# Sums of squares of the first RMSNorm taken per token from a token-major copy of x

## The diff under test

Before, ScalarE squares each tile of 128 features, VectorE adds the eight squares, TensorE takes the mean over the partitions with a matrix of 1/1024 (all rows get the same sum, so a row of factors lies on every partition) and makes the column form with thin products; ScalarE takes roots and VectorE reciprocals of both.

After, x is loaded a second time with tokens on the partitions (7 tiles of up to 128 tokens by 1,024 features). ScalarE squares a tile in place and sums along it in the same instruction, giving one number for each token. Root and reciprocal are taken of these columns alone. TensorE spreads them to all partitions by multiplying a column, broadcast, with the identity, and ScalarE copies the result from PSUM. The own and sample tiles are loaded ahead of the halo, and the halo's token tiles behind weight unit 9, in memory that V and the attention weights take later.

```diff
@@ -187,9 +187,7 @@
         at = region("k_room", [P, 2, 2, HALO + OWN])
         start = at[0]
         kp = place(at, "kp", [P, 2, 2, HALO + OWN], F32R)
-        at = [start]
-        sqx = place(at, "sqx", [P, 2, C_U])
-        sqsum = place(at, "sqsum", [P, NT])
+        xt_own = place([start], "xt_own", [P, 3, D])
         f_hi = place([start], "f_hi", [P, KD, W], F32R)
 
         at = region("q_room", [P, 2, 2, OWN], [P, 2, 2, OWN], [P, 6, OWN])
@@ -202,11 +200,16 @@
         xu = sb("xu", [P, KD, NU])
         kT = sb("kT", [P, 2, NT])
         qT = sb("qT", [P, W])
-        v = sb("v", [P, VT, AW])
+        start = region("v_room", [P, VT, AW])[0]
+        v = place([start], "v", [P, VT, AW])
+        xt_halo = place([start], "xt_halo", [P, 3, D])
         comb = sb("comb", [P, 2, 2, BAND])
         rstd = sb("rstd", [P, NT])
-        rcol = sb("rcol", [P, 2 * VT])
-        probs = sb("probs", [P, 2, BAND])
+        rcol = sb("rcol", [P, VT])
+        sumsq = sb("sumsq", [P, VT])
+        start = region("probs_room", [P, 2, BAND])[0]
+        probs = place([start], "probs", [P, 2, BAND])
+        xt_s = place([start], "xt_s", [P, D])
         tmp = sb("tmp", [P, 3, NU])
         cst = sb("cst", [P, C_ALL])
         ident = sb("ident", [P, P])
@@ -338,13 +339,17 @@
             for i in range(1, 4):
                 sp.dma_start(xu[:, 2 * i:2 * i + 2, :], x_u[:, 2 * i:2 * i + 2, :]).then_inc(xu_in[i], 16)
             loads(1, 3)
+            sp.dma_start(xt_own[:, :, :], x_t[:, 3:6, :]).then_inc(xt_in[0], 16)
+            sp.dma_start(xt_s[0:DEC, :], x_t[0:DEC, 6, :]).then_inc(xt_in[1], 16)
             sp.dma_start(xh[:, 0:2, :], x_h[:, 0:2, :]).then_inc(xh_in[0], 16)
             load(3)
             sp.dma_start(xh[:, 2:4, :], x_h[:, 2:4, :]).then_inc(xh_in[1], 16)
             load(4)
             for i in range(2, 4):
                 sp.dma_start(xh[:, 2 * i:2 * i + 2, :], x_h[:, 2 * i:2 * i + 2, :]).then_inc(xh_in[i], 16)
-            loads(SLOTS, W_QK + 1)
+            loads(SLOTS, W_V + 2)
+            sp.dma_start(xt_halo[:, :, :], x_t[:, 0:3, :]).then_inc(xt_in[2], 16)
+            loads(W_V + 2, W_QK + 1)
             load_bias(0)
             load_bias(1)
             sp.wait_ge(u_whole, FT)
@@ -445,6 +450,14 @@
                 return last
 
 
+            def spread_roots(t0, t1):
+
+                for t in range(t0, t1):
+                    n = P if t < VT - 1 else DEC
+                    last = pe.matmul(bank(7)[:, (t - t0) * P:(t - t0) * P + n], rcol[0:n, t:t + 1].to_broadcast([n, P]),
+                                     ident[0:n, 0:n], start=True, stop=True)
+                return last
+
             pe.wait_ge(setup, 2)
             for i in range(WARM):
                 pe.matmul(bank(6)[:, 0:P], ones_d[:, :], ident[:, :], start=True, stop=True)
@@ -458,13 +471,12 @@
 
                 if j == 7:
 
-                    pe.wait_ge(roots, 1)
+                    pe.wait_ge(rstd_ready, 1)
                 project(W_U + j, bank(j)[:, 0:NU], lambda k: a_hi[:, k, C_U:NT], lambda k: a_lo[:, k, C_U:NT],
                         range(KD), ready=split_ready if j == 0 else None).then_inc(unit_done, 1)
-                if j == 1:
-
-                    pe.wait_ge(sq_added, KD)
-                    pe.matmul(bank(7)[:, 0:NU], ones_d[:, :], sqsum[:, C_U:NT], start=True, stop=True).then_inc(sums_u, 1)
+                if j == 2:
+                    pe.wait_ge(rcol_ready, 1)
+                    spread_roots(3, VT).then_inc(spread, 1)
 
 
             for s in range(4):
@@ -490,23 +502,18 @@
                         last.then_inc(unit_done, 1)
                     elif s == 3:
                         last.then_inc(v_done, 1)
-                if s == 0:
+                if s == 2:
 
                     pe.wait_ge(a_scaled, FT)
-                    pe.wait_ge(sq_added, 2 * KD)
-                    pe.matmul(bank(7)[:, 0:C_U], ones_d[:, :], sqsum[:, 0:C_U], start=True, stop=True)
-                    for t in range(VT):
-                        n = P if t < VT - 1 else DEC
-                        last = pe.matmul(bank(7)[0:n, R0 + 2 * t:R0 + 2 * t + 2], sqsum[:, t * P:t * P + n],
-                                         ones_d[:, 0:2], start=True, stop=True)
-                    last.then_inc(sums_h, 1)
+                    pe.wait_ge(rcol_ready, 2)
+                    spread_roots(0, 3).then_inc(spread, 1)
 
             def run(r):
 
                 n, i, c0, c1, out = run_of(r)
                 if r == 0:
 
-                    pe.wait_ge(roots, 3)
+                    pe.wait_ge(rstd_ready, 2)
                 elif r <= 3:
 
                     pe.wait_ge(v_ready, r)
@@ -726,14 +733,16 @@
                 act.activation(a_hi[:, k, c0:c1], src[:, k, :], ACT.Copy,
                                scale=cst[:, C_GMIX + k:C_GMIX + k + 1]).then_inc(ah_hi if halo else au_hi, 1)
 
-            def square(k, halo):
-                src, m = (xh, C_U) if halo else (xu, NU)
-                n = KD * halo + k
-                if n >= 2:
-
-                    act.wait_ge(sq_added, n - 1)
-                act.activation(sqx[:, n % 2, 0:m], src[:, k, :], ACT.Square).then_inc(squared, 1)
-
+            def token_squares(t):
+
+                m = P if t < VT - 1 else DEC
+                src = xt_halo[:, t, :] if t < 3 else xt_own[:, t - 3, :] if t < 6 else xt_s[0:DEC, :]
+                act.wait_ge(xt_in[2 if t < 3 else 0 if t < 6 else 1], 16)
+                act.activation(src, src, ACT.Square, accum_out=sumsq[0:m, t:t + 1]).then_inc(squared, 1)
+
+            def root(t0, t1, m):
+                act.activation(rcol[0:m, t0:t1], sumsq[0:m, t0:t1], ACT.Sqrt, scale=1.0 / D,
+                               bias=RMS_EPS).then_inc(rooted, 1)
 
             act.wait_ge(setup, 2)
             act.activation(stats[:, 0, 0:1], ident[:, 0:1], ACT.Sqrt)
@@ -741,13 +750,14 @@
             highs(0, 1)
             for k in range(KD):
                 split_high(k, 0)
-            for k in range(KD):
-                square(k, 0)
-                if k == 1:
+                if k == 3:
                     highs(1, 2)
             highs(2, 3)
-            act.wait_ge(sums_u, 1)
-            act.activation(rstd[:, C_U:NT], bank(7)[:, 0:NU], ACT.Sqrt, bias=RMS_EPS).then_inc(roots, 1)
+            for t in range(3, VT):
+                token_squares(t)
+            act.wait_ge(squared, 4)
+            root(3, 6, P)
+            root(6, 7, DEC)
 
             def gate(c):
 
@@ -762,38 +772,38 @@
                 else:
                     act.wait_ge(unit_done, W_QK)
                 act.activation(v[0:m, i, :], bank(i)[0:m, :], ACT.Copy,
-                               scale=rcol[0:m, 2 * i:2 * i + 1]).then_inc(v_ready, 1)
+                               scale=rcol[0:m, i:i + 1]).then_inc(v_ready, 1)
 
             for k in range(0, 4):
                 split_high(k, 1)
-                square(k, 1)
                 if k in (0, 2):
                     highs(3 + k // 2, 4 + k // 2)
+            act.wait_ge(spread, 1)
+            act.activation(rstd[:, 3 * P:NT], bank(7)[:, 0:NT - 3 * P], ACT.Copy).then_inc(rstd_ready, 1)
             gate(0)
             highs(5, 6)
             for k in range(4, 7):
                 split_high(k, 1)
-                square(k, 1)
                 if k == 5:
                     highs(6, 7)
             highs(7, 8)
             gate(1)
             highs(8, 9)
             split_high(7, 1)
-            square(7, 1)
             highs(9, 10)
             gate(2)
-            highs(10, W_QK)
+            highs(10, 11)
             gate(3)
-
-            act.wait_ge(sums_h, 1)
-            act.activation(rstd[:, 0:C_U], bank(7)[:, 0:C_U], ACT.Sqrt, bias=RMS_EPS).then_inc(roots, 1)
-            act.activation(rcol[0:DEC, 2 * VT - 2:2 * VT], bank(7)[0:DEC, R0 + 2 * VT - 2:R0 + 2 * VT],
-                           ACT.Sqrt, bias=RMS_EPS)
-            act.activation(rcol[:, 0:2 * VT - 2], bank(7)[:, R0:R0 + 2 * VT - 2], ACT.Sqrt,
-                           bias=RMS_EPS).then_inc(roots, 1)
-            highs(W_QK, W_QK + 3)
-            act.wait_ge(rcol_ready, 1)
+            for t in range(3):
+                token_squares(t)
+            highs(11, W_QK)
+            act.wait_ge(squared, 7)
+            root(0, 3, P)
+
+            highs(W_QK, W_QK + 1)
+            act.wait_ge(spread, 2)
+            act.activation(rstd[:, 0:3 * P], bank(7)[:, 0:3 * P], ACT.Copy).then_inc(rstd_ready, 1)
+            highs(W_QK + 1, W_QK + 3)
             for i in range(VT):
                 evacuate_v(i)
             highs(W_QK + 3, W_QK + 4)
@@ -958,17 +968,6 @@
                                          in1=a_hi[:, k, c0:c1].bitcast(F32), op0=ALU.mult,
                                          op1=ALU.subtract).then_inc(ah_lo if halo else au_lo, 1)
 
-            def add_squares(k, halo):
-                c0, c1 = (0, C_U) if halo else (C_U, NT)
-                n = KD * halo + k
```

(38 more changed lines are left out.)

## What the kernel has to compute

```python
def rmsnorm(x, g):
    y = x * lax.rsqrt(jnp.mean(x * x, axis=-1, keepdims=True) + RMS_EPS)
    return y * g
...
z = rmsnorm(x, g_mix) @ w_in
q, k, v, u = jnp.split(z, [ATTN_WIDTH, 2 * ATTN_WIDTH, 3 * ATTN_WIDTH], axis=-1)
a, g = jnp.split(u, 2, axis=-1)
u = a * jax.nn.sigmoid(g)                  # then causal depthwise conv of 31 taps, LayerNorm, swish
```

## Where the time went without the edit

| | |
|---|---|
| time, median of 3 runs | 462.19 us (461.22 to 464.17) |
| profiled execution | 462.17 us, span of its slowest core 460.4 us |
| spans of the cores | 452.2 to 460.4 us, granted clock 0.933 to 0.958 |
| busy TensorE | 400.7 us (87%) |
| busy VectorE | 284.9 us (62%) |
| busy ScalarE | 214.8 us (47%) |
| busy GpSimd | 89.5 us (19%) |
| moved by DMA | 64.08 MB, mean 139 GB/s |

### Profiler output for the unedited kernel

How to read it: one execution, slowest core, us unless ns; L and a number is a source line. 1 busy time by engine, 2 the same in 40 slices (tenths; PEclk the granted TensorE clock), 3 DMA queues, 4 the chain that set the end, 5 groups by cost and what they waited for, 6 DMA issues and landing times.

```text
span 460.4 us, 7185 instructions; the slowest of 8 cores (452.2 to 460.4 us)
## 1 busy us (share of the span) xinstructions
PE 400.7 (87%) x2869; PEld 373.6 (81%) x2869; DVE 284.9 (62%) x547; ACT 214.8 (47%) x350; POOL 89.5 (19%) x48
## 2 busy tenths in 40 slices
PE   5999899950379989898998899999999999999970
PEld 4989677750378878857797899999999999999960
DVE  1899996999978877625159544444444444454442
ACT  4785311500365766634237555555555555454420
POOL 1000000000000000000006244444444444444411
PEclk9899979995598999999998899999999999999995
DMA  8963461230042433291064456566666656666506
GB/s 216 314 225 127 127 72 47 53 132 0 0 103 87 133 103 112 70 253 43 0 187 139 133 184 182 180 184 184 184 186 184 184 184 189 193 197 209 175 0 93
DMA packets 19704, 64.08 MB, mean 139 GB/s; under 512 B 3092, under 2 KB 4756, under 8 KB 19416
## 3 DMA queue, kind: packets, MB, share of 16 engines
q1 hardware_dynamic: 19400, 63.36, 48.2%
q10 hardware_dynamic: 272, 0.27, 0.4%
HBM read 61.42 MB, written 2.45 MB: 139 GB/s over the span
## 4 chain that ended last, share of the span: by engine, by line
PE 62%; DVE 20%; ACT 7%; issue 5%; DMA 4%; DVEq 0%; SPq 0%; ACTq 0%
DVE y L1007 9%; PE s_psum L439 8%; PE s_psum L440 8%; PE s_psum L444 8%; PE a_psum L444 4%; PE a_psum L440 4%; PE a_psum L439 4%; PE o_psum L582 4%; DMA w_raw<-w_units 4%; PE r_psum L444 3%; ACT w_hi L716 2%; DVE w_lo L949 2%; PE r_psum L439 2%; PE r_psum L440 2%; PE s_psum L566 2%
## 5 line engine op out<-in xcount | busy, mean ns | idle before, releaser
L409 POOL TENSOR_TENSOR w_lo<-w_raw,w_hi 128x1024 fp32r<-128x1024 f32 x35 | 85.7, 2447 | 350.6 <-ACT w_hi L716 350.6
L716 ACT ACTIVATE w_hi<-w_raw 128x1024 fp32r<-128x1024 f32 x96 | 101.4, 1058 | 62.1 <-DMA w_raw<-w_units 60.9
L949 DVE TENSOR_TENSOR w_lo<-w_raw,w_hi 128x1024 fp32r<-128x1024 f32 x61 | 76.5, 1257 | 37.1 <-ACT w_hi L716 37.1
L1007 DVE SCALAR_TENSOR_TENSOR y<-u,cst,y 128x290 f32<-128x290 f32 x120 | 54.8, 515 | 1.1
L439 PE MATMUL s_psum<-f_hi,w_hi 128*128 128x260 f32 x168 | 41.0, 282 | 0.0
L440 PE MATMUL s_psum<-f_lo,w_hi 128*128 128x260 f32 x168 | 41.0, 282 | 0.0
L439 PEld LDWEIGHTS s_psum<-f_hi,w_hi 128*128 128x128 f32 x168 | 31.6, 188 | 0.0
L440 PEld LDWEIGHTS s_psum<-f_lo,w_hi 128*128 128x128 f32 x168 | 31.6, 188 | 0.0
L439 PE MATMUL a_psum<-f_hi,w_hi 128*128 128x260 f32 x96 | 23.9, 286 | 0.0
L444 PE MATMUL s_psum<-f_hi,w_lo 128*128 128x260 f32 x168 | 23.5, 282 | 0.0
L582 PE MATMUL o_psum<-pT,v 128*64 128x256 f32 (+1 forms) x96 | 20.2, 362 | 3.8 <-DVE oa_lo L1130 3.0
(11 more groups left out here) (280 smaller groups left out, 1068.2 us busy)
## 6 DMA issues: line engine op xcount, KB each, us to landing
w_raw<-w_units SPq DMA_DIRECT2D x96, 512.0 KB, 4.4
comb<-band_bias SPq DMA_DIRECT2D x8, 640.0 KB, 5.4
xh<-x_h SPq DMA_DIRECT2D x4, 482.0 KB, 13.8
xu<-x_u SPq DMA_DIRECT2D x4, 318.0 KB, 6.9
ckT<-cache_kT SPq DMA_DIRECT2D x1, 1024.0 KB, 7.3
cv<-cache_v SPq DMA_DIRECT2D x1, 1024.0 KB, 11.0
y_out<-xu SPq DMA_DIRECT2D x3, 260.0 KB
k_out<-kT SPq DMA_DIRECT2D x4, 130.0 KB, 3.0
```

The costliest lines, as they stand in the source:

```text
L409: pool.tensor_tensor(w_lo[:, n % SLOTS, :], w_raw[:, n % SLOTS, :], w_hi[:, n % SLOTS, :].bitcast(F32), ALU.subtract).then_inc(lo_done["po ...
L716: act.activation(w_hi[:, n % SLOTS, :], w_raw[:, n % SLOTS, :], ACT.Copy).then_inc(hi_done, 1)
L949: dve.tensor_tensor(w_lo[:, n % SLOTS, :], w_raw[:, n % SLOTS, :], w_hi[:, n % SLOTS, :].bitcast(F32), ALU.subtract).then_inc(lo_done["dve ...
L1007: dve.scalar_tensor_tensor(out=y[:, c, :], in0=u[:, c, t:t + YW], scalar=w, in1=y[:, c, :], op0=ALU.mult, op1=ALU.add).then_inc(tap_done, 1)
```

## Measured

Slower: a run takes 0.82% more time than it did.

The kernel after took 465.53 us (median of 12 runs, 463.92 to 469.21) beside 462.29 us for the kernel before (12 runs); the ratio is 1.0082, 95% interval 1.0052 to 1.0111. It is slower by 0.8%, where 1.5% faster was forecast. Every ratio here is taken over undisturbed executions run beside each other (those in which no half of the chip's cores ran at a lower granted clock and some per cent longer), so it is not quite the quotient of the medians beside it, which are over all. The profiled execution took 468.96 us, span of its slowest core (core 7) 466.8 us.

A forecast was written before the change was run, and what follows sets the result against it. VectorE's convolution taps were taken as the bound, starting when TensorE frees a weight slot. TensorE's 7.5 us saved less 0.5 us added gave 7.0 us: 462.2 to 455.2 us, range 451 to 460.

The forecast's parts named there:

- VectorE's taps set the end of this part: From 77.10 to 118 us VectorE's convolution taps run without a gap, so the stretch ends earlier only if it starts earlier.
- What counts is how early TensorE frees the slot of unit 14: Taps start behind a weight unit whose load (70.61 us, 4.15 us) waits for a slot TensorE frees after V's second quarter.
- TensorE's way gets shorter by 7.5 us of pauses and products, and longer by 0.5: Before the slot is freed, TensorE loses four things, 7.5 us; spreading the first four tiles' factors adds an estimated 0.5 us.
- the pause: TensorE's idle 1.94 us in front of the halo means, waiting for VectorE's last gate product, was to go.
- the means: TensorE's mean products for the halo, 1.08 us, were to go.
- the thin products: TensorE's 14 thin products, 1.64 us, were to go.
- the slow stretch: Behind TensorE's idle time, some 15 matmuls at 0.43 in place of 0.24 us were to speed up, saving 2.9 us.
- ScalarE's trade is nearly even: ScalarE trades eight narrow squares for four 1,024-wide ones, at nearly even cost.
- The strongest way to the other side: 1.70 MB loaded ahead of halo and weight unit 3, 5.5 us; if all stalls TensorE, 463.6 us; mostly hidden expected.
- The gain of 7.0 us: Sum of TensorE's savings less the added spread products: 462.2 to about 455.2 us.

## Review

### Why the prediction was wrong

The change made the kernel slower, 465.53 us against 462.29 us, ratio 1.0082. The loss comes from the restart, the moment at which VectorE has the low part of weight unit 14 and goes on with 88 convolution taps: it came later, at 78.7 to 82.9 us on the eight cores against 75.3 to 77.1 us. Two waits stand in a row ahead of it, and either one, without the other, left nearly the whole loss.

The first is the place of the second spread, which carries the halo's factors, in ScalarE's list. TensorE makes the spread after the third quarter of V, ScalarE waits for it until 75 to 77 us, and the high parts of weight units 13 and 14, which VectorE needs, stand behind that wait. With the second load of x left out (ScalarE squared as many elements of the x already there) and all else in its place, the kernel took 464.7 us, ratio 1.0074, ScalarE idle 21.32 us in front of the copy and VectorE 7.92 us behind it, with both weight units there. So this wait alone is enough for the loss.

The second is the load of unit 14 behind the output stores, which comes last on the two cores that ended last (13.97 us from issue to landing on the slowest, where it took 4.15 us before). With the copy put behind the two high parts, and nothing else changed, the kernel still took 465.45 us, ratio 1.0064, and in its traced execution, one of the quicker ones at 461.98 us, that load came last on three cores; its usual, slower executions are not traced. With the copy put there and the output stores behind the loads of units 13 and 14, it took 461.04 us, ratio 0.9990: the loss was gone. How much the stores' edit gives by itself wasn't tried.

Point by point:

- **VectorE's taps set the end of this part.** Right: they run without a gap from the restart on in every trace, and LayerNorm's first sum moved with it, from 122.0 to 126.8 us on the slowest core.
- **What counts is how early TensorE frees the slot of unit 14.** This is the step that failed. On the slowest core TensorE freed the memory for unit 14 (its slot) at 65.6 us instead of 70.6, and the restart moved from 77.1 to 81.9 us. The forecast carried the way from slot to taps (a load of 4.15 us, high part, low part, 6.5 us in all) over unchanged from the trace before; it measured 16.3 us. It didn't ask what the changed program puts into the same lists. The diff moves the halo's sums from behind the first quarter of V to behind the third and puts a wait for them ahead of two weight units; the moved load competes with stores that went out at 62.2 us instead of 56.2, and took 13.97 us.
- **TensorE's way gets shorter by 7.5 us of pauses and products, and longer by 0.5.** Right in its terms: the pause, the means, the thin products and the slow stretch are gone (granted clock 1.00 from 54 to 77 us, where it was 0.85), and the spread of the own and sample tokens' factors took 1.00 us in the chain against 0.55 for the mean it replaces. Missed was a new stall: the high part of unit 1 now stands after the fourth split of x, ScalarE waits there 2.90 us for its load, and TensorE is through with its first unit at 20.2 us instead of 17.0. At unit 14's slot TensorE was 5.0 us earlier, not 7.0.
- **ScalarE's trade is nearly even.** Its sum is (215.1 against 214.8 us busy), but the forecast looked at the own and sample tokens alone. The three squares of halo tokens, 3.1 us, stand ahead of the high part of unit 11, and VectorE waited 4.61 us for it. With the copy and the stores moved as above and the high part of unit 1 put back behind all splits, putting these squares behind unit 11 took the ratio from 0.9963 to 0.9907.
- **The strongest way to the other side is the load of 1.70 MB ahead of the halo, worth 463.6 us if it all reached TensorE.** The time was 2 us above that, for another reason. Without any second load the loss stayed (1.0074), and with all of it and four places moved (copy, stores, unit 1, halo squares) the kernel took 456.47 us, ratio 0.9907. The forecast put the halo's token tiles (1.57 MB, loaded ahead of unit 10) at nothing. They weren't: ScalarE waited for unit 10, 3.9 to 5.2 us on five cores, the stores went out late behind that, and on none of the cores was there such a wait with the second load left out.
- **The gain of 7.0 us.** It was there to be had for the most part: with the four places moved, 0.9907 is 4.3 us of 462.3. That 4.3 of 7.0 us came out doesn't confirm the forecast's sum, as that kernel also moves places which the sum did not weigh. The work removed was real; the order of the lists gave it back.

The Trainium skill's "Trainium Architecture — The Big Picture", section "Inside one NeuronCore", says that each engine has its own instruction stream and meets the others only at semaphores. The traces agree, and show what a wait in such a stream holds back: with the second load of x left out, two high parts whose weights were there ran off at once after 21.32 us of idling.

### What to carry to other kernels

When a change moves a producer later, look at what stands behind its consumer's wait in that engine's list, before summing what the engines save: here a copy of 0.49 us, needed by nobody for some time, held two weight units and through them the taps. If an engine's busy time falls and the time doesn't, read the restart of the bounding engine on every core: here it was alike within 1.2 us where a place in a list held it and no load was late, and lay 4.2 us apart where loads were late on some cores. And test an obstacle together with the next one behind it: here the removal of one of two that stood in a row showed nearly nothing in the time (1.0064 where it had been 1.0082).

### What the runs showed that was not expected

- The output stores and cache copies slow a weight load in either order. Behind them the load of 512 KB took 13.97 us on core 7 of the kernel after, and 10.6 us (unit 13) in the kernel before; with them issued just after it, in the kernel before, it arrived at 78.8 us on core 1, some 7 us after it went out; with them drained it took 4.15 us. From 68 to 72 us of the kernel after, at 66 GB/s for a DMA share of 0.74, it is pieces of 4,096 and 7,680 bytes that pass slowly, and why isn't known. In the kernel before, merely to move the stores behind the loads cost 0.46% (0.16 to 0.75%).
- The scatter between cores vanished without the second load of x: restarts at 79.0 to 80.2 us, spans at 460.3 to 462.5 us, against 78.7 to 82.9 and 457.2 to 466.8 us with it. The load made cores unlike and the slowest restart 2.7 us later in these two executions, and still the ratios of the two kernels, 1.0082 and 1.0074, can't be told apart.
- The time follows the restart of the middle cores, not that of the latest. The median restart of the eight cores lay at 76.6 us in the kernel before and at 80.2 us in the kernel after. It lay at 79.6 us without the second load, at 72.1 us with the four places moved and at 75.0 us with three of them (halo squares left), and at 79.2 us in the kernel before with its stores moved. That is 3.6, 3.0, -4.5, -1.6 and 2.6 us from the first, where the ratios give 3.8, 3.4, -4.3, -1.7 and 2.1 us. With the copy alone moved it lay at 76.6 us, and that traced execution took 461.98 us, as long as the kernel before. The latest restart moved by only 2.7 us with the four places moved. Each trace is of one execution, and why the middle cores count isn't shown.
